# Samples' recurrence in a DeltaNet layer: the old state's decay moved from VectorE to GpSimd, and one norm step placed earlier

### What is the reference?

```python
    def step(state, inp):
        qi, ki, ui, wi, gi, ai = inp
        v_new = ui - jnp.einsum('bhcd,bhde->bhce', wi, state)
        o = (jnp.einsum('bhcd,bhde->bhce', qi * jnp.exp(gi)[..., None], state)
             + jnp.einsum('bhcj,bhje->bhce', ai, v_new))
        g_last = gi[..., -1]
        k_dec = ki * jnp.exp(g_last[..., None] - gi)[..., None]
        state = state * jnp.exp(g_last)[..., None, None] + jnp.einsum('bhcd,bhce->bhde', k_dec, v_new)
        return state, o
...
    o, s_new = chunk_gated_delta(q, k, v, beta, g, s0.astype(jnp.float32))
    o = rmsnorm(o, norm_w) * jax.nn.silu(z.astype(jnp.float32).reshape(B, S, HV, DV))
    y = o.reshape(B, S, VAL_DIM).astype(h.dtype) @ w_out
```

### What was edited?

In groups 0 to 2 the steps `s_new_values`, `s_outputs`, `s_o_norm` and `s_o_gate` stand one, two, two and two places earlier, so that the norm comes ahead of the first half of the update in each engine's order. In all four groups GpSimd multiplies the old state by its decay, one operation of 128x1024 elements per head, two heads once the first two heads' state products are done and two once the others are. VectorE's update then has one subtraction of a whole bank (128x512) per head and half in place of four fused multiply-and-subtract operations of 128x128, and waits for GpSimd's later step `s_spread`.

```diff
@@ the plan, for each group
-            for at, step in zip(((6, 8, 10, 12, 14), (5, 6, 7, 8, 9))[late],
+            for at, step in zip(((6, 7, 8, 10, 12), (5, 6, 7, 8, 9))[late],
                                 ("s_right_side", "s_new_values", "s_outputs", "s_o_norm", "s_o_gate")):
                 put(s + at, step, g)
+            for h in range(4):
+                put(s + (1, 1, 5, 5)[h], "s_scale", g, h)
             put(s + 9, "s_spread", g)
             for half in range(2):
                 put(s + 11 + 4 * half, "s_update", g, half)
@@ GpSimd
+                        elif step == "s_scale":
+                            pool.wait_ge(s_pe, s_pe_at(g, "state0" if c < 2 else "state1"))
+                            pool.tensor_tensor(Ss[:, c], Ss[:, c], eg_s[:, c, NS - 1::NS].unsqueeze(2).broadcast_to([P, NB, P]), ALU.mult)
@@ VectorE
                         elif step == "s_update":
+                            dve.wait_ge(vnm_r, g + 1)
                             for h in range(4):
                                 dve.wait_ge(ds_s, 8 * g + 4 * c + h + 1)
-                                for k in range(4):
-                                    part = Ss[:, h, 4 * c + k, :]
-                                    last_col = NS * (4 * c + k + 1) - 1
-                                    last = dve.scalar_tensor_tensor(part, part, eg_s[:, h, last_col:last_col + 1],
-                                                                    (e0, e1, e2, e3)[h][:, k * P:(k + 1) * P], ALU.mult, ALU.subtract)
-                                last.then_inc(ss_r, 1)
+                                part = Ss[:, h, 4 * c:4 * c + 4, :]
+                                dve.tensor_tensor(part, part, (e0, e1, e2, e3)[h].rearrange("p (b v) -> p b v", b=4), ALU.subtract)\
+                                   .then_inc(ss_r, 1)
```

### What does the profiler show before the change?

How to read it: one execution, slowest core, us unless ns; L and a number is a source line. 1 busy time by engine, 2 the same in 40 slices (tenths; PEclk the granted TensorE clock), 3 DMA queues, 4 the chain that set the end, 5 groups by cost and what they waited for, 6 DMA issues and landing times. The chain is left out here.

```text
span 2406.5 us, 45328 instructions
## 1 busy us (share of the span) xinstructions
PE 2262.9 (94%) x17767; PEld 2176.3 (90%) x17767; DVE 1601.0 (67%) x3008; ACT 1067.0 (44%) x2180; POOL 1089.7 (45%) x841
## 2 busy tenths in 40 slices
PE   7999999699999999999997899898997988999998
PEld 6999999499999999999996898788886888999998
DVE  5786585778585787865854756767665347776585
ACT  4443344354353454433446446363552324443353
POOL 2665563056565636655643022040223642665562
PEclk9999999899999999999999999999998998999999
DMA  3223323012424222333223344424445351232322
GB/s 126 80 93 101 106 84 107 21 53 89 122 89 123 90 78 80 95 99 106 84 59 91 88 114 125 133 61 129 138 133 156 98 179 45 84 102 89 105 84 77
DMA packets 298702, 235.62 MB, mean 98 GB/s; under 512 B 45531, under 2 KB 288884, under 8 KB 298203
## 3 DMA queue, kind: packets, MB, share of 16 engines
q1 hardware_dynamic: 298491, 232.72, 31.8%
HBM read 207.22 MB, written 27.93 MB: 98 GB/s over the span
## 5 line engine op out<-in xcount | busy, mean ns | idle before, releaser
L895 POOL TENSOR_TENSOR w_l<-raw,w_h 128x512 fp32r<-128x512 f32 (+1 forms) x424 | 528.9, 1268 | 309.0 <-ACT w_h L1637 308.9
L895 POOL TENSOR_TENSOR w_l<-wsum,w_h 128x512 fp32r<-128x512 f32 x216 | 332.6, 1548 | 365.5 <-ACT w_h L1637 365.5
L1150 PE MATMUL acc<-hid,w_h 128*128 128x272 f32 x2432 | 462.9, 289 | 11.8 <-DVE y L2245 11.8
L1637 ACT ACTIVATE w_h<-raw 128x512 fp32r<-128x512 f32 (+1 forms) x576 | 323.1, 585 | 170.1 <-PE acc L1150 115.4
L1150 PEld LDWEIGHTS acc<-hid,w_h 128*128 128x128 f32 x2432 | 384.7, 189 | 13.3 <-issue 13.3
L1150 PE MATMUL acc<-hid,w_l 128*128 128x272 f32 x1216 | 350.6, 288 | 0.0
L2247 DVE TENSOR_TENSOR y<-acc,y 128x272 f32<-128x272 f32 x192 | 84.7, 441 | 253.6 <-PE acc L1150 230.9
L1637 ACT ACTIVATE w_h<-wsum 128x512 fp32r<-128x512 f32 x216 | 134.9, 625 | 259.9 <-DVE wsum L2182 243.9
L1150 PEld LDWEIGHTS acc<-hid,w_l 128*128 128x128 f32 x1216 | 230.2, 189 | 0.0
L1348 PE MATMUL acc<-hhi,dhi 128*128 128x272 f32 (+1 forms) x1040 | 198.6, 313 | 23.4 <-DVE dlo L2520 5.7
L2166 DVE TENSOR_TENSOR w_l<-raw,w_h 128x512 fp32r<-128x512 f32 x152 | 173.8, 1151 | 34.8 <-ACT w_h L1637 32.9
(11 more groups left out here) (342 smaller groups left out, 5951.0 us busy)
## 6 DMA issues: line engine op xcount, KB each, us to landing
raw<-in_w_ffn_gate_dram SPq DMA_DIRECT2D x44, 1024.0 KB, 5.3
raw<-in_w_ffn_up_dram SPq DMA_DIRECT2D x44, 1024.0 KB, 5.3
raw<-in_w_ffn_down_dram SPq DMA_DIRECT2D x48, 768.0 KB, 4.3
wraw<-in_dn_w_in_dram SPq DMA_DIRECT2D x48, 512.0 KB, 4.3
raw<-in_w_ffn_down_dram SPq DMA_DIRECT2D x16, 512.0 KB, 3.4
room<-in_state_delta_dram SPq DMA_DIRECT2D x16, 512.0 KB, 4.7
out_delta_sample_dram<-room SPq DMA_DIRECT2D x16, 512.0 KB, 5.9
wraw<-in_dn_w_out_dram SPq DMA_DIRECT2D x16, 512.0 KB, 4.3
```

The costliest lines, as they stand in the source:

```text
L895: pool.tensor_tensor(w_l[o % RING][:, 0:n, :], source(step, i), w_h[o % RING][:, 0:n, :].bitcast(F), ALU.subtract)\
L1150: last = pe.matmul(acc[m][:, hf, 0:HT], w[o % RING][:, k % HK4, :], hid[:, k, z, cols(hf)], start=(k == 0 and j == 0), stop=(k == step.til ...
L1637: act.activation(w_h[o % RING][:, 0:n, :], source(step, i), ACT.Copy).then_inc(op_hi, 1)
```

### How long did it take before?

| what | before |
|---|---|
| time, median of 3 runs | 2409.21 us (2403.81 to 2411.23) |
| profiled execution | 2408.26 us |
| its span in the trace | 2406.5 us |
| TensorE busy | 2262.9 us, 94% of the span |
| VectorE busy | 1601.0 us, 67% |
| ScalarE busy | 1067.0 us, 44% |
| GpSimd busy | 1089.7 us, 45% |
| mean granted TensorE clock | 0.977 of full speed |
| samples' update on VectorE (L2716) | 128 operations, median 340 ns, from 1524.5 to 1964.6 us |

### Did it help?

Change in run time: +0.61%.

The changed kernel takes 2422.1 us (median; 2416.92 to 2426.55) against 2407.91 us before on the same chip: a ratio of 1.0061, with a 95% interval of 1.0047 to 1.0075. It is 14.2 us slower, the forecast way; the prediction gave 2421 us.

A forecast was written before the change was run, and what follows sets the result against it. The prediction took the end of VectorE's solve, not TensorE's pause, to set the price: 5 us later per group, 15 us over three, less about 3 us in the last, net 12 us slower: 2421 us, range 2408 to 2431 us.

The forecast's parts named there:

- the 2397 us: Strongest other side: GpSimd's four operations stop no VectorE work, some 12 us gained in all; chance of faster 0.14.
- The pause at the norm: TensorE's 5.9 us stop per group, 17.6 us in all, claimed already nearly hidden by its wait for the inverted blocks.
- GpSimd's price: In VectorE's solve: four GpSimd operations each stop VectorE for about 1.6 us, 6.4 us per group.
- the shorter update: VectorE's half update falls from 4.21 to about 2.8 us, 1.45 us less per half.
- The prediction's 12 us: Net slowdown: solve ends 5 us later in three groups, 15 us, less about 3 us in the last group.
- the 3 us that the last group was to win: Last group, which has no solve: wins about 2 x 1.45 = 3 us from its shorter half updates.
- some more: Beyond the net 12 us: perhaps further loss where TensorE's longer wait at the blocks costs it clock; no size given.

### Why was the prediction right?

**The main cause.** The change put four GpSimd multiplications of 128x1024 per group beside VectorE's solve. GpSimd reading SBUF and a VectorE operation with two SBUF inputs ran one after the other, so each multiplication held the solve (VectorE's inversion of the diagonal blocks) up by some 1.6 us. The solves of the three groups grew from 34.2 us each to 39.6, 41.3 and 41.2 us, and TensorE depends on what VectorE produces in them and behind them. The growth is passed on almost whole: from the end of one solve to the start of the next the changed kernel takes 113.8 and 112.4 us, the kernel before 112.6 and 113.2 us. The multiplications alone, with their results thrown into scratch, made the kernel before 24.7 us slower (ratio 1.0103, 1.0088 to 1.0118). Memsets of the same tile at the same places made no difference (1.0008, 0.9996 to 1.0020) and stretched nothing. The changed kernel without the decay took 2396.52 us and was 11.0 us faster than before, close to the 2397 us that the prediction gave for multiplications that hold nothing up.

The stretched solve is the price of the multiplications in this place, and not the only one that they can have. Held back until the solve had ended, with VectorE's update behind them, they stretched no solve (30.7 us in all three groups), but the kernel took 2409.32 us, ratio 1.0009 (1.0001 to 1.0018). The kernel before with the norm early and the update's first half behind the solve took 2392.23 us, ratio 0.9937 (0.9924 to 0.9951). Behind the solve the multiplications stood ahead of the update and of GpSimd's own operand splits, for which TensorE waited up to 10.55 us.

**The pause at the norm was nearly hidden.** The prediction said that the 17.6 us for which TensorE stopped at the samples' norm would come back as a wait for the inverted blocks. That held in time: with the earlier norm alone the kernel took 2404.7 us against 2407.5 (ratio 0.9993, 0.9984 to 1.0002). The wait for the blocks grew from 4.2 to 15.5 us, and that for the samples' new values from 2.6 to 7.7 us. As a reason it holds for the first two groups, where TensorE used the blocks within 0.2 us of when it did before. In the third the kernel before had no wait for the blocks that could hide the pause; without it TensorE used them 2.8 us earlier, though that solve lasted 4.9 us longer, for the most part because GpSimd's operand splits came to lie in its end. That the whole came out at nothing is in part luck. In the changed kernel the earlier norm doesn't matter either: with the norm put back, 2421.53 us, ratio 1.0059 against 1.0061.

**The size of GpSimd's price.** 1.6 us per multiplication and 6.4 us per group were predicted. Each stretched operation lost 1.6 to 1.7 us (1.99 against 0.26 us, 2.07 against 0.39 us), so the term was right, but not whole: with the multiplications alone the solves grew by 6.7, 8.9 and 6.8 us. That part of the sum was too small, and one further part can be seen. VectorE's split for the projections comes late with the stretched operations, TensorE waits up to 4.73 us for it, then runs at a lower clock for a while, and what it makes for VectorE comes late in turn. In the second and the third solve of the changed kernel VectorE then stands idle for 1.81 and 1.78 us, waiting for the samples' state products. The row of the second:

```profile
1666.41 0.29 DVE L2710 TENSOR_TENSOR spare<-spare,aux 128x128 f32<-128x128 f32 x1 [1.81 <-PE aux L1538]
```

**What the shorter update gives back.** 1.45 us per half were predicted, from a single subtraction of 0.69 us. Four in a row took 2.46 us, so the half got 1.75 us shorter. Without GpSimd's multiplications the solve got shorter by 1.2 to 1.4 us.

**Net.** The prediction's 12 us (three groups at 5 us, less 3 us in the last) against 14.2 us measured is a sum in which two misses nearly cancel, so that coming this close was in part luck. The solves grew by 5.4, 7.0 and 7.0 us, 19.5 us in all before rounding, and not 15; 3.6 us of the difference are VectorE's two idle times named above. But in the third group TensorE came to the blocks without a wait before, so there was slack: the blocks went out 19.1 us later than before (1842.76 against 1823.70 us), and TensorE used them 16.3 us later (1858.43 against 1842.13 us). From there to the end the changed kernel won 2.5 us back (its span is 13.8 us longer), near the 3 us that the last group was to win. With the change in the last group alone the ratio was 0.9981 (0.9972 to 0.9990); that the last group gains is likely by it, its size isn't settled.

**TensorE's clock.** The prediction allowed "some more" for it behind the longer wait at the blocks. It has a larger part than that, and begins earlier. The stretch of the four groups, in the kernel before and in the changed one (start and end, length, busy time and instructions of TensorE, its weight loads, VectorE, ScalarE and GpSimd, granted clock, share of the DMA engines, GB/s):

```profile
1470.00:1980.00 510.00, 460.23 (x3959) 423.34 (x3959) 307.53 (x668) 218.79 (x436) 154.27 (x137) 0.97 0.46 131
```

```profile
1470.00:1994.00 524.00, 471.14 (x3959) 435.61 (x3960) 314.22 (x572) 219.17 (x437) 188.71 (x153) 0.95 0.44 127
```

The same 3959 matmuls are busy 10.9 us longer, while TensorE's idle time grew by 3.1 us only, from 49.8 to 52.9 us: the idle time of the removed pause came back as other waits, and most of the 14 us shows as slower matmuls. Read in windows of 1 us, the granted clock is 0.50 of full speed, the 1.2 GHz level, for some 27 us of this stretch before and some 51 us in the changed kernel. The longest of these times follows a wait of 3.71 us for VectorE's split, inside the second solve:

```profile
1653.00:1663.00 10.00, 9.16 (x41) 9.16 (x42) 9.45 (x23) 1.70 (x3) 0.00 (x0) 0.50 0.36 108
```

Sixteen of the state products for which VectorE waits there take 3.42 us at that clock, and 1.85 us at full clock right behind it. The times behind the pause at the norm in the kernel before, and behind the 6.40 us wait for the blocks in the changed kernel:

```profile
1528.80:1533.00 4.20, 4.18 (x18) 4.20 (x19) 1.75 (x6) 3.32 (x5) 0.92 (x2) 0.50 0.46 62
```

```profile
1545.60:1550.40 4.80, 4.80 (x27) 4.74 (x24) 2.23 (x4) 0.00 (x0) 0.00 (x0) 0.50 1.10 322
```

Before, the slow time lay ahead of the wait for the blocks, of which 0.20 us was still left in that group, so that it was hidden; now it lies behind that wait. How the 14 us divide between waits and clock was not measured; in the profiled executions the mean granted clock of the whole span was 0.979 without the multiplications, 0.970 with them and 0.977 in the kernel before.

### What carries over to other kernels?

Before work goes from VectorE to GpSimd, look at the operands of the VectorE operations that will run beside it: where both are in SBUF and GpSimd reads SBUF, the work isn't moved but put in line, at GpSimd's speed, while the same work on ScalarE (2398.88 us) or a VectorE operation with one PSUM input beside GpSimd's (0.44 us, as without) was not held up. When an engine's pause is removed, ask what it waits for next: here removing a pause of 17.6 us gave nothing that can be told from none (0.9993) while the solve ended no earlier. Moving 4.2 us of VectorE work from ahead of the solve's end to behind it, with the earlier norm and no engine changed, gave 2392.23 us, ratio 0.9937 (0.9924 to 0.9951), where the change measured here gave 1.0061.

### What was not expected?

- VectorE seems to hold GpSimd up too, in the one place where this can be seen. In the changed kernel the first multiplication beside a 0.80 us VectorE operation with two SBUF inputs took 2.66 us, where the median of the sixteen is 1.92 us. The Trainium skill's page SBUF — State Buffer, section 🔬 SBUF: two separate sides, says that whichever of the two starts first holds the shared port pair for the whole instruction. In this trace GpSimd's instruction is shown from 0.08 us before VectorE's (1496.92 and 1497.00 us), so the rows agree that one of them waits, but can't show which began first.
- Work that no edit touched can fall into the collision. With the earlier norm alone, GpSimd's operand splits moved into the end of the third solve, which lasted 39.1 us in place of 34.2 us, most of it by operations of 0.18 to 0.21 us that took 1.2 to 2.3 us.
